# The low parts of the second feed-forward block's down-projection tiles, on VectorE instead of GpSimd

## The chip, the cores and the metric

The kernel runs on the 8 cores of one Trainium2 chip. Each core computes a slice of 128 output tokens from the same weights and does not talk to the others. The metric is the device time of the slowest core in microseconds. Engines are named as the profile names them: PE is TensorE (PEld its weight loads), DVE is VectorE, ACT is ScalarE, POOL is GpSimd, SP is SyncE, whose queue issues the weight transfers.

## What is computed

Two layers over 1024 tokens of width 1024: an RWKV-7 time mix, a feed-forward block, a sliding-window attention, and a second feed-forward block, with an RMSNorm ahead of and behind each. The part that matters here is the second feed-forward block:

```python
def swiglu_ffn(x, w_gate_up, w_down):
    h = x @ w_gate_up
    gate, up = h[..., :D_FF], h[..., D_FF:]
    return (jax.nn.silu(gate) * up) @ w_down
...
        h = swiglu_ffn(rmsnorm(x, norm_g[i, 2]), ffn_w_gate_up[i], ffn_w_down[i])
        x = x + rmsnorm(h, norm_g[i, 3])
```

`D_FF` is 2816, which is 22 blocks of 128.

## The kernel before

**Precision.** All weights are float32. PE multiplies a value as a sum of two parts: the high part is the value rounded to `fp32r`, the low part is the difference. ACT makes the high part of a weight tile (`cwh`, a 128x1024 tile, line 1403, in `c_round`). The low part (`cwl`) is `ring - cwh`, a 128x1024 subtraction with both inputs in SBUF. It is made either by DVE (line 1802, in `c_lo`) or by POOL (line 660, in `splits`). The list `pool_splits` says for each tile which of the two does it: `c_lo` returns at once for a tile that POOL has, and `wait_split` makes the reader wait on POOL's counter or on DVE's.

**The order of the tiles.** After the first stage the weights are one sequence of 512 KB tiles. In a feed-forward block this is gate 0, up 0, gate 1, up 1, down 0, gate 2, up 2, down 1 and so on: in step `f` PE multiplies gate `f`, up `f` and down `f-1`. SP loads the tiles into `ring`, which has 8 places; tile `n` is issued when the low part of tile `n-8` is made. `cwh` and `cwl` have 4 places each, and ACT rounds tile `n` once PE is done with tile `n-4`.

**One step of the second block.** Each engine works through its own program in order, and semaphores tie them.

- PE (line 679, a helper that issues every matmul): gate `f`, up `f`, down `f-1`. Each tile is 8 pairs of matmuls: `cwh` against both parts of the activations (256 columns), then `cwl` against the high part (128 columns). Ahead of down `f-1` it waits for the tile's low part and for `hhl` of block `f-1`, the hidden activations.
- DVE: adds the two halves of the gate's PSUM result into `sg` (line 1834), makes the low part of the up tile of the next step (line 1802), adds the halves of up's result into `hid` (line 1834), multiplies `sg` by `hid` into `hid` (line 1915, both inputs in SBUF, 128x128), subtracts for the low part of `hhl` (line 1919, 128x128), and makes the low part of gate `f+2` (line 1802).
- ACT: rounds up `f+1` (line 1403), computes silu of `sg` (line 1489), rounds down `f`, rounds `hid` into the high part of `hhl` (line 1496), and rounds gate `f+2`.
- POOL: the low part of down `f` (line 660), as soon as ACT has rounded it. It has nothing else to do in this block.

The first feed-forward block has the same order, but twice the tokens, so its tiles take PE longer; there POOL makes the low parts of the down tiles as well. Between blocks a function `boundary` does the norms and the residual sum on all four engines.

The functions that the change touches, with the profile's line numbers:

Of the kernel before, what the change touches and what calls it, by code (L numbers as in the profile page):

```python
# [68 lines left out]
def c_tiles():  # L69

    def ffn(L):
        seq = []
        for f in range(FT + 1):
            if f < FT:
                seq += [(f"gate{L}", f), (f"up{L}", f)]
            if f >= 1:
                seq += [(f"down{L}", f - 1)]
        return seq
    qkv = [("qkv", t) for t in (8, 9, 10, 11, 0, 1, 2, 3, 4, 5, 6, 7)]
    return ([("wo", t) for t in range(8)] + ffn(0) + qkv + [("ao", t) for t in range(8)] + ffn(1))  # L80


SEQ = c_tiles()
# [58 lines left out]
def build_program(nc, xT, wt, par, lora2, lorag, cbase, crst, cat, out):  # L142
    ctx = ExitStack()
    with ctx:
# [276 lines left out]
        POST_ALL = [e for f in range(2 * NSTEP) for e in POST_AT.get(f, ())]  # L421


        pool_splits = [k.startswith("down") or (k == "qkv" and t in (1, 3, 5, 7)) or (k == "ao" and t < 3) for k, t in SEQ]

# [9 lines left out]
        def c_hi_tile(n):  # L437
            return woh[:, EARLY[n], :] if n in EARLY else cwh[:, n % WBUF, :]

        def c_lo_tile(n):  # L440
            return wo_lo[EARLY[n]] if n in EARLY else cwl[:, n % WBUF, :]
# [81 lines left out]
        def _(pool):  # L523
# [120 lines left out]
            def boundary(i):  # L644
                lo, hi = cols_c(i)
                for m in BY_POOL:
                    pool.wait_ge(scaled, KT * i + m + 2)
                    pool.tensor_tensor(x[:, m:m + 2, lo:hi], x[:, m:m + 2, lo:hi], y[:, m:m + 2, lo:hi], ALU.add).then_inc(res_pool, 2)
                if i == 3:
                    return  # L650
                for kt in range(1, KT, 2):
                    pool.wait_ge(nhi_ready, KT * i + kt + 1)
                    pool.tensor_tensor(xhl[:, kt, 1, lo:hi], xn[:, kt, lo:hi], xhl[:, kt, 0, lo:hi].bitcast(F32),  # L653
                                       ALU.subtract).then_inc(n_odd, 1)

            def splits(part):
                for n in range(NC_TILES):
                    if pool_splits[n] and SEQ[n][0] == part:
                        pool.wait_ge(cw_hi, n + 1)
                        pool.tensor_tensor(c_lo_tile(n), ring[:, n % RING, :], c_hi_tile(n).bitcast(F32), ALU.subtract).then_inc(cw_lo_p, 1)  # L660
# [8 lines left out]
                s3 = sc[:, it, :].rearrange("p (i c) -> p i c", c=2 * P)  # L669
                pool.tensor_tensor(s3, s3, st[:, it, 5, :].unsqueeze(2).to_broadcast([P, 4, 2 * P]), ALU.mult).then_inc(p_n, 1)  # L670
            boundary(2)
            splits("down1")
            boundary(3)


# [1398 lines left out]
```

## Time and profile before

| | us |
|---|---|
| time, median of 3 runs | 1423.48 (1422.81 to 1426.14) |
| span of the profiled execution (slowest core, core 4) | 1424.3 |
| spans of the other cores in it | 1413.1 to 1420.5 |
| PE busy | 1234.4 (87%) |
| DVE busy | 891.5 (63%) |
| ACT busy | 779.5 (55%) |
| POOL busy | 462.1 (32%) |

The profiled execution has no separate time beside its span, which lies 0.8 us above the median and inside the three runs. The busy figures are means over the whole kernel, whose stages have different limits. The second feed-forward block takes some 150 us near the end, from about 1265 to 1413.5 us, and only the rows of that stretch say what the change moves.

### The profile page before, as it was taken

The numbers are of one execution on the slowest core, as the hardware profiler recorded it, in microseconds if no ns is written. First come the engines' busy times: TensorE is split into PE (matmuls) and PEld (weight loads), VectorE is DVE, ScalarE is ACT, GpSimd is POOL, SyncE is SP. The second block draws the span as 40 slices with busy tenths as digits, with TensorE's granted clock in tenths as the row PEclk, the third lists the DMA queues.
The fourth block names the chain that finished last, engine by engine and source line by source line (L and its number), as shares of the span: only waits on it lengthen the run. The fifth ranks groups of instructions, "written<-read, shape, count | busy, mean of one in ns | idle before, by whom it ended". The sixth has DMA issues, their size and how long they took to land.

```text
span 1424.3 us, 29783 instructions; the slowest of 8 cores (1413.1 to 1424.3 us)
## 1 busy us (share of the span) xinstructions
PE 1234.4 (87%) x11820; PEld 999.6 (70%) x11820; DVE 891.5 (63%) x1452; ACT 779.5 (55%) x2073; POOL 462.1 (32%) x391
## 2 busy tenths in 40 slices
PE   1867999998788888898888888999999998798886
PEld 1755666686566666666666666789999977588886
DVE  2898103323666667666767675366566577778887
ACT  2554223323777777777777777244444445454553
POOL 1375112412343434333333331213222224323333
PEclk9889999999999999999999999999999999899998
DMA  7210433412011100001110030325555533337771
GB/s 195 89 59 21 172 133 119 155 75 89 31 31 32 32 32 32 31 32 33 42 34 33 26 140 17 104 73 172 184 185 185 181 101 123 114 120 233 231 238 52
DMA packets 45175, 141.71 MB, mean 99 GB/s; under 512 B 4784, under 2 KB 6960, under 8 KB 45040
## 3 DMA queue, kind: packets, MB, share of 16 engines
q1 hardware_dynamic: 39504, 119.82, 26.5%
q0 software_dynamic: 5248, 19.34, 3.5%
q8 instruction: 96, 1.57, 0.4%
q10 hardware_dynamic: 288, 0.66, 0.2%
q14 instruction: 39, 0.32, 0.1%
HBM read 122.49 MB, written 17.30 MB: 98 GB/s over the span
## 4 chain that ended last, share of the span: by engine, by line
PE 51%; ACT 20%; DVE 20%; issue 5%; DMA 2%; POOL 2%; DVEq 0%; ACTq 0%; POOLq 0%
PE ps L679 50%; ACT Xb L1286 7%; DVE hid L1915 4%; DVE cwl L1802 3%; ACT Btk L1286 2%; ACT Ktk L1286 2%; DVE xl L1617 2%; ACT cwh L1403 2%; DVE xs L1629 2%; DMA h<-xT 1%; ACT T L1366 1%; DVE h L1606 1%; ACT rhs_sb L1324 1%; POOL xl L532 1%; PE ps L774 1%
## 5 line engine op out<-in xcount | busy, mean ns | idle before, releaser
L679 PE MATMUL ps<-xhl,cwh 128*128 128x256 f32 x1184 | 241.5, 303 | 3.2 <-POOL xhl L653 2.3
L1403 ACT ACTIVATE cwh<-ring 128x1024 fp32r<-128x1024 f32 x152 | 157.7, 1051 | 109.0 <-PE ps L679 108.8
L679 PEld LDWEIGHTS ps<-xhl,cwh 128*128 128x128 f32 x1184 | 198.2, 191 | 5.8 <-POOL xhl L653 3.4
L679 PE MATMUL ps<-xhl,cwl 128*128 128x128 f32 (+1 forms) x800 | 201.1, 251 | 0.0
L660 POOL TENSOR_TENSOR cwl<-ring,cwh 128x1024 fp32r<-128x1024 f32 x48 | 115.9, 2415 | 230.1 <-ACT cwh L1403 230.1
L1802 DVE TENSOR_TENSOR cwl<-ring,cwh 128x1024 fp32r<-128x1024 f32 x104 | 131.4, 1265 | 57.5 <-ACT cwh L1403 54.5
L1702 DVE STREAM_TRANSPOSE XTb<-ps 64x256 f32<-64x256 f32 x256 | 114.6, 448 | 64.2 <-PE ps L679 59.4
L679 PEld LDWEIGHTS ps<-xhl,cwl 128*128 128x128 f32 x800 | 153.3, 192 | 0.0
L1286 ACT ACTIVATE Xb<-ps 64x128 f32<-64x128 f32 x512 | 138.0, 269 | 20.0 <-DVE XTb L1702 15.0
L679 PE MATMUL ps<-XTb,Mh 128*64 128x128 f32 x1280 | 106.5, 285 | 39.8 <-ACT Xb L1286 35.5
L1582 DVE TENSOR_TENSOR wl<-wst,wh 128x1024 fp32r<-128x1024 f32 x27 | 37.3, 1382 | 149.1 <-ACT wh L1178 149.1
L616 POOL TENSOR_SCALAR SP<-S,pend 128x64 f32<-128x64 f32 x120 | 63.8, 531 | 203.0 <-DVE S L1722 175.2
L679 PE MATMUL ps<-hhl,cwh 128*128 128x256 f32 x528 | 107.7, 301 | 21.3 <-DVE hhl L1919 21.3
L679 PE MATMUL ps<-xh,wh 128*128 128x512 f32 (+1 forms) x296 | 99.0, 414 | 30.6 <-DVE xl L1617 26.7
L679 PEld LDWEIGHTS ps<-XTb,Mh 128*64 128x64 f32 x1280 | 70.5, 137 | 64.5 <-issue 54.8
L679 PE MATMUL ps<-Xb,Wc 128*64 128x128 f32 x1280 | 108.0, 291 | 0.1
L1696 DVE TENSOR_TENSOR Wc<-ps,cb 128x256 f32<-128x256 f32 x160 | 67.6, 423 | 64.3 <-PE ps L679 62.6
L679 PEld LDWEIGHTS ps<-hhl,cwh 128*128 128x128 f32 x528 | 88.0, 191 | 23.9 <-POOL cwl L660 23.2
L679 PEld LDWEIGHTS ps<-xh,wh 128*128 128x128 f32 x296 | 55.5, 196 | 60.3 <-issue 32.7
L679 PE MATMUL ps<-xl,wh 128*128 128x512 f32 (+1 forms) x296 | 94.5, 399 | 0.0
L679 PE MATMUL ps<-xh,wl 128*128 128x512 f32 (+1 forms) x296 | 94.1, 398 | 0.0
L679 PE MATMUL ps<-hhl,cwl 128*128 128x256 f32 (+1 forms) x352 | 88.9, 253 | 0.0
(254 smaller groups left out, 2692.9 us busy)
## 6 DMA issues: line engine op xcount, KB each, us to landing
ring<-wt SPq DMA_DIRECT2D x160, 512.0 KB, 4.3
rkv_scratch<-ost POOLq DMA_DIRECT2D x32, 512.0 KB, 2.9
wst<-wt SPq DMA_DIRECT2D x27, 512.0 KB, 3.5
T<-rkv_scratch SPq DMA_DIRECT2D x32, 256.0 KB, 3.5
kin<-rkv_scratch SPq DMA_DIRECT2D x16, 256.0 KB, 3.0
vin<-rkv_scratch SPq DMA_DIRECT2D x16, 256.0 KB, 4.6
h<-xT SPq DMA_DIRECT2D x4, 767.0 KB, 23.6
h<-xT SPq DMA_DIRECT2D x1, 1028.0 KB, 19.4
```

The lines of the kernel that those rows point to most:

```text
L616: pool.tensor_scalar(SP[:], S[:], pend[:, j % 3, f // 3:f // 3 + 1], None, ALU.mult).then_inc(sp_ready, 1)
L660: pool.tensor_tensor(c_lo_tile(n), ring[:, n % RING, :], c_hi_tile(n).bitcast(F32), ALU.subtract).then_inc(cw_lo_p, 1)
L679: return pe.matmul(o, a, b, start=start, stop=stop, skip_group_check=True)
L1286: return act.activation(dst[HD * x_:HD * x_ + HD].rearrange("q (p y) c -> q p y c", y=2)[:, :, y_, :], src[HD * y_:HD * y_ + HD].rearrange ...
L1403: act.activation(c_hi_tile(n), ring[:, n % RING, :], ACT.Copy).then_inc(cw_hi, 1)
L1582: dve.tensor_tensor(wl[:, n % 2, :], wst[:, n % 2, :], wh[:, n % 2, :].bitcast(F32), ALU.subtract).then_inc(w_split, 1)
L1617: dve.tensor_tensor(op_tile(j, kt, 1), op_whole(j, kt), op_tile(j, kt, 0).bitcast(F32), ALU.subtract).then_inc(x_even, 1)
L1629: stt(out=xs[:, kt % 4, lo:hi], in0=xx[:, kt, lo:hi], scalar=par_col(MIX + KT * MIX_ROW[j] + kt), in1=h[:, kt, lo + 1:hi + 1], op0=ALU.mul ...
L1696: dve.tensor_tensor(Wc[g][:], low, each(m_t[m]), ALU.mult).then_inc(wr[g], 1)
L1702: dve.transpose(XTb[g][hh, :, i, :], high[hh, :, :]).then_inc(xt_r[g], 1)
L1802: dve.tensor_tensor(c_lo_tile(n), ring[:, n % RING, :], c_hi_tile(n).bitcast(F32), ALU.subtract).then_inc(cw_lo, 1)
L1915: dve.tensor_tensor(hid[:, f % 2, 0:w], sg[:, f % 2, 0:w], hid[:, f % 2, 0:w], ALU.mult).then_inc(up_r, 1)
```

## The change

`pool_splits` no longer lists the tiles of `down1`, and POOL's program loses its 22 subtractions for them. `c_lo` does them on DVE instead, at the place where it was called and returned at once: for most blocks between the product (line 1915) and the subtraction for `hhl` (line 1919). What reads a down tile now waits on DVE's counter, and so does SP before it reuses the tile's place in `ring`. Nothing that is computed changes.

```diff
-        pool_splits = [k.startswith("down") or (k == "qkv" and t in (1, 3, 5, 7)) or (k == "ao" and t < 3) for k, t in SEQ]
+        pool_splits = [k == "down0" or (k == "qkv" and t in (1, 3, 5, 7)) or (k == "ao" and t < 3) for k, t in SEQ]
...
             boundary(2)
-            splits("down1")
             boundary(3)
```

One line is gone, so line 1802 is 1801 afterwards, 1834 is 1833, 1915 is 1914, and 1919 is 1918.

**DVE, one step in the middle of the block.** The rows name the line, the operation, output and inputs, the size, and the semaphores waited for (`cw_tile_used` comes from PE, `cw_hi_ready`, `silu_ready` and `hidden_hi` from ACT). Before:

```order
L1834 TENSOR_REDUCE sg<-ps 128x128 [waits cw_tile_used]
L1802 TENSOR_TENSOR cwl<-ring,cwh 128x1024 [waits cw_hi_ready]
L1834 TENSOR_REDUCE hid<-ps 128x128 [waits cw_tile_used]
L1915 TENSOR_TENSOR hid<-sg,hid 128x128 [waits silu_ready,vector_step]
L1919 TENSOR_TENSOR hhl<-hid,hhl 128x128 [waits hidden_hi]
L1802 TENSOR_TENSOR cwl<-ring,cwh 128x1024 [waits cw_hi_ready]
```

Now:

```order
L1833 TENSOR_REDUCE sg<-ps 128x128 [waits cw_tile_used]
L1801 TENSOR_TENSOR cwl<-ring,cwh 128x1024 [waits cw_hi_ready]
L1833 TENSOR_REDUCE hid<-ps 128x128 [waits cw_tile_used]
L1914 TENSOR_TENSOR hid<-sg,hid 128x128 [waits silu_ready,vector_step]
L1801 TENSOR_TENSOR cwl<-ring,cwh 128x1024 [waits cw_hi_ready]
L1918 TENSOR_TENSOR hhl<-hid,hhl 128x128 [waits hidden_hi]
L1801 TENSOR_TENSOR cwl<-ring,cwh 128x1024 [waits cw_hi_ready]
```

The low part of the down tile stands between the product and the `hhl` subtraction, with a wait of its own on ACT's rounding.

**DVE, the last two steps of the block.** Before, from the product of block 20 on:

```order
L1915 TENSOR_TENSOR hid<-sg,hid 128x128 [waits silu_ready,vector_step]
L1919 TENSOR_TENSOR hhl<-hid,hhl 128x128 [waits hidden_hi]
L1834 TENSOR_REDUCE sg<-ps 128x128 [waits cw_tile_used]
L1834 TENSOR_REDUCE hid<-ps 128x128 [waits cw_tile_used]
L1915 TENSOR_TENSOR hid<-sg,hid 128x128 [waits silu_ready,vector_step]
L1919 TENSOR_TENSOR hhl<-hid,hhl 128x128 [waits hidden_hi]
L1933 TENSOR_REDUCE y<-ps 128x2x128 [waits sum_bank_full] x3
```

Now:

```order
L1914 TENSOR_TENSOR hid<-sg,hid 128x128 [waits silu_ready,vector_step]
L1801 TENSOR_TENSOR cwl<-ring,cwh 128x1024 [waits cw_hi_ready]
L1918 TENSOR_TENSOR hhl<-hid,hhl 128x128 [waits hidden_hi]
L1801 TENSOR_TENSOR cwl<-ring,cwh 128x1024 [waits cw_hi_ready]
L1833 TENSOR_REDUCE sg<-ps 128x128 [waits cw_tile_used]
L1833 TENSOR_REDUCE hid<-ps 128x128 [waits cw_tile_used]
L1914 TENSOR_TENSOR hid<-sg,hid 128x128 [waits silu_ready,vector_step]
L1918 TENSOR_TENSOR hhl<-hid,hhl 128x128 [waits hidden_hi]
L1932 TENSOR_REDUCE y<-ps 128x2x128 [waits sum_bank_full] x3
```

Down 20 and down 21 are both made in the step of block 20, so nothing is added behind the last product.

**POOL, from the attention's probabilities to its end.** Before:

```order
L670 TENSOR_TENSOR sc<-sc,st 128x1024 [waits denominators_ready] x4
L648 TENSOR_TENSOR x<-x,y 128x2x128 [waits y_scaled] x2
L653 TENSOR_TENSOR xhl<-xn,xhl 128x128 [waits normed_hi] x4
L660 TENSOR_TENSOR cwl<-ring,cwh 128x1024 [waits cw_hi_ready] x22
L648 TENSOR_TENSOR x<-x,y 128x2x128 [waits y_scaled] x2
```

Now:

```order
L670 TENSOR_TENSOR sc<-sc,st 128x1024 [waits denominators_ready] x4
L648 TENSOR_TENSOR x<-x,y 128x2x128 [waits y_scaled] x2
L653 TENSOR_TENSOR xhl<-xn,xhl 128x128 [waits normed_hi] x4
L648 TENSOR_TENSOR x<-x,y 128x2x128 [waits y_scaled] x2
L144 UNCONDITIONAL_BRANCH
```

The 22 subtractions are gone, and POOL has no instruction between the boundary ahead of the block and the one behind it.

## Rows read from the trace of the kernel before

**Rows 1.** Stretches: us, each engine's busy us, PE's clock, DMA share, GB/s.

```profile
1310.00:1340.00 30.00, 24.72 (x208) 24.12 (x208) 25.01 (x26) 14.86 (x22) 11.22 (x5) 1.00 0.76 236
1340.00:1370.00 30.00, 25.77 (x219) 25.29 (x218) 25.44 (x27) 16.02 (x24) 9.56 (x4) 1.00 0.77 232
```

**Rows 2.** Waits, 1264 to 1414: waiter and releaser, total us, times, longest us.

```profile
ACT hhl L1496 <- DVE hid L1915: 55.4, 21, 2.7
PEld ps L679 <- POOL cwl L660: 23.2, 19, 2.0
PE ps L679 <- DVE hhl L1919: 21.3, 20, 1.9
DVE cwl L1802 <- ACT cwh L1403: 12.4, 19, 0.7
DVE hhl L1919 <- ACT hhl L1496: 7.9, 21, 0.4
```

**Rows 3.** Timeline of one step, without PE: start us, us, engine, line, operation, [idle before].

```profile
1319.92 1.22 DVE L1802 TENSOR_TENSOR cwl<-ring,cwh 128x1024 fp32r<-128x1024 f32 x1 [0.66 <-ACT cwh L1403]
...
1321.07 0.42 DVE L1834 TENSOR_REDUCE sg<-ps 128x128 f32<-128x256 f32 x1
...
1321.40 1.22 DVE L1802 TENSOR_TENSOR cwl<-ring,cwh 128x1024 fp32r<-128x1024 f32 x1
...
1321.73 1.04 ACT L1403 ACTIVATE cwh<-ring 128x1024 fp32r<-128x1024 f32 x1
...
1322.53 0.42 DVE L1834 TENSOR_REDUCE hid<-ps 128x128 f32<-128x256 f32 x1
...
1322.85 2.39 POOL L660 TENSOR_TENSOR cwl<-ring,cwh 128x1024 fp32r<-128x1024 f32 x1 [4.40 <-ACT cwh L1403]
...
1322.98 2.41 DVE L1915 TENSOR_TENSOR hid<-sg,hid 128x128 f32<-128x128 f32 x1
...
1325.43 0.31 ACT L1496 ACTIVATE hhl<-hid 128x128 fp32r<-128x128 f32 x1 [2.65 <-DVE hid L1915]
1325.64 1.99 ACT L1403 ACTIVATE cwh<-ring 128x1024 fp32r<-128x1024 f32 x2
1325.77 0.29 DVE L1919 TENSOR_TENSOR hhl<-hid,hhl 128x128 fp32r<-128x128 f32 x1 [0.38 <-ACT hhl L1496]
...
1326.72 1.23 DVE L1802 TENSOR_TENSOR cwl<-ring,cwh 128x1024 fp32r<-128x1024 f32 x1 [0.65 <-ACT cwh L1403]
```

**Rows 4.** Line 1915 alone: duration ns min/median/max, first and last start us.

```profile
L1915 DVE TENSOR_TENSOR hid<-sg,hid x22: 899/2407/2411, 1271.3 to 1408.5; 128x128 f32<-128x128 f32 x22
```

**Rows 5.** Timeline of the first step: up 0 starts, the first product, down 0 starts.

```profile
1268.25 0.33 PE L679 MATMUL ps<-xhl,cwh 128*128 128x256 f32 x1
...
1269.65 2.40 POOL L660 TENSOR_TENSOR cwl<-ring,cwh 128x1024 fp32r<-128x1024 f32 x1 [1.74 <-ACT cwh L1403]
...
1271.30 0.90 DVE L1915 TENSOR_TENSOR hid<-sg,hid 128x128 f32<-128x128 f32 x1 [0.58 <-ACT sg L1489]
...
1272.18 1.22 DVE L1802 TENSOR_TENSOR cwl<-ring,cwh 128x1024 fp32r<-128x1024 f32 x1
...
1273.32 0.28 DVE L1919 TENSOR_TENSOR hhl<-hid,hhl 128x128 fp32r<-128x128 f32 x1
...
1273.52 0.42 DVE L1834 TENSOR_REDUCE sg<-ps 128x128 f32<-128x256 f32 x1
...
1273.80 0.33 PE L679 MATMUL ps<-hhl,cwh 128*128 128x256 f32 x1
```

**Rows 6.** Timeline: the first matmul of down 20 and of down 21.

```profile
1407.71 0.36 PE L679 MATMUL ps<-hhl,cwh 128*128 128x256 f32 x1 [1.06 <-DVE hhl L1919]
...
1411.60 0.36 PE L679 MATMUL ps<-hhl,cwh 128*128 128x256 f32 x1 [1.86 <-DVE hhl L1919]
```

**Rows 7.** A stretch with 8 tile loads in flight, columns as in the first group.

```profile
828.00:830.00 2.00, 2.00 (x66) 1.86 (x63) 1.78 (x6) 1.03 (x5) 0.88 (x2) 1.00 1.04 418
```

**Rows 8.** Landing of the tile loads issued from 1230 to 1410.

```profile
DMA to landing us min/median/max: 3.1/4.5/5.9
```

## Prediction, made before the changed kernel was run

> **What bounds the kernel now.** The change touches 150 us of 1424, so I first read what each engine does in that stretch. In the middle of the second feed-forward block PE is busy 82 to 86% at full clock, DVE 83 to 85%, ACT about half, POOL a third, and the DMA engines 76% [rows 1]. No engine is full, so a cycle of waits sets the pace, and a table of waits tells who closes it. PE waits 20 times for `hhl` from DVE, 21.3 us in all, ACT waits 55.4 us for DVE's product, and DVE waits only for short ACT steps that follow its own product [rows 2]. So DVE leads and PE follows.
>
> The timeline of one step shows the cycle [rows 3]. From one gate subtraction (1319.92) to the next (1326.72) it is 6.80 us: 1.15 to the reduction of `sg`, 0.33 to the subtraction of the up tile, 1.13 to the reduction of `hid`, 0.45 to the product, 2.45 until ACT can round `hhl`, 0.21 to ACT's rounding of the next gate tile, 1.08 until DVE may subtract it. The waits are alike from step to step: 20 of PE's make 21.3 us, the one shown in full below is 1.06 [rows 2, 6].
>
> Now the reader should look at the product: a 128x128 multiplication takes 2.41 us, while the `hhl` subtraction of the same size takes 0.29 [rows 3]. Beside it POOL's subtraction runs from 1322.85 to 1325.24, and the product ends at 1325.39. The first product tells the same with other numbers: it starts at 1271.30, POOL's subtraction ends at 1272.05, and the product ends at 1272.20 after only 0.90 us [rows 5]. So the product's length is not its own: it ends 0.15 us after POOL ends, wherever it began. Its median is 2407 ns and its shortest 899 [rows 4]. The DVE reductions that overlap POOL's subtraction read PSUM and stay at 0.42.
>
> The Trainium skill, "SBUF — State Buffer", section "SBUF: two separate sides", has a rule for this: a DVE instruction with two SBUF inputs and a GpSimd instruction that reads SBUF take the same port pair as a lock for a whole instruction, and the later one is blocked. The trace agrees, by the two pairs of end times above. By this rule the product would take 0.3 us as soon as POOL is silent; without the rule, 2.4 us could be its own price, which is a rival below.
>
> **What PE needs by itself.** PE goes from up 0 (1268.25) through gate 1 and up 1 to down 0 (1273.80) without a wait [rows 5]: 5.55 us for three tiles, 1.85 per tile. A step has three tiles, so PE's own step is 5.55 us.
>
> **The change, part by part.**
>
> Removed: 22 POOL subtractions of 2.39 us. POOL's time is worth nothing by itself, but what it does to the product is. The unblocked product isn't in the trace. Lower bound: the 0.28 us of the `hhl` subtraction, the same size with two SBUF inputs. Upper bound: 2.41, all its own. I take 0.29, since the first product, 0.90 long with 0.75 of it beside POOL, already excludes anything above 0.90.
>
> Added: 22 DVE subtractions, which cost 1.14 us each until the next instruction starts (1272.18 to 1273.32, [rows 5]). 20 of them stand between the product and the `hhl` subtraction. There they delay `hhl`, and behind it the gate subtraction.
>
> DVE's cycle afterwards has two ways from the product's start to the gate subtraction. Through DVE: product 0.29 less the 0.07 by which the next instruction overlaps it, 1.14 for the new subtraction, 0.20 for `hhl` (1273.32 to 1273.52, [rows 5]), so 1.56. Through ACT: 0.29 + 0.04 + 0.21 + 1.08, so 1.62. The longer counts. With the other pieces, 1.15 + 0.33 + 1.13 + 0.45, the cycle is 4.68 us. That is 0.87 less than PE's 5.55. So PE becomes the bound, and the new subtraction is hidden behind PE's work; with POOL still blocking the product it would not be.
>
> The new waits. The subtraction of down `f` waits for ACT's rounding, which may start when PE is done with up `f` and takes 1.04 [rows 3]. Behind it DVE has queued `hhl`, and PE waits for that. Counted from the end of up `f`: about 1.1 for the rounding, 1.2 for the subtraction, 0.3 for `hhl`, so ready at 2.6. PE comes to down `f` after down `f-1`, gate `f+1` and up `f+1`, at 5.55. The slack is 2.9 us. ACT has three roundings of 1.04 and two short steps of 0.31 in a step, under 4 us of 5.55.
>
> SP's queue now waits for DVE where it waited for POOL. Three tiles of 512 KB in 5.55 us are 283 GB/s; the block runs at 232 to 236 with the engines 76% busy, which scales to some 305 at full share [rows 1]. The other end is the 418 GB/s of a stretch with eight tile loads in flight [rows 7]. Both are above 283. A load is issued when the tile eight places ahead is split, and is wanted eight tiles later less some 2.5 us, so after 8 x 1.85 - 2.5 = 12.3 us; loads land in 4.5 us, 5.9 at most [rows 8]. I cost the feed at nothing.
>
> The ends of the block. Down 21 is now split one step early, inside DVE's slack, so nothing follows the last product but `hhl`. That takes 0.45 + 0.29 + 0.31 + 0.3 plus small gaps, some 1.5 us after up 21, and PE has down 20 (1.85) to do meanwhile. So the stop of 1.86 us ahead of down 21 [rows 6] goes too. Ahead of up 0 nothing changes: those waits belong to the norm.
>
> **The sum.** Between the first matmul of down 0 (1273.80) and that of down 20 (1407.71) lie 133.91 us [rows 5, 6]; 20 steps at 5.55 need 111.0. Saved: 22.9. From down 20 to down 21 it is 3.89 us [rows 6] and needs 1.85. Saved: 2.0. Together 24.9. What lies behind down 21 is only moved. Against the profile's 1424.3 this gives 1399.4; against the median of 1423.5 it gives **1398.5 us**.
>
> **The rivals.**
>
> (a) The feed becomes the bound. For it: 283 GB/s for 110 us is more than any stretch of this block holds, and all eight cores ask for it at once. Against it: the 418 GB/s of the stretch with eight loads [rows 7]. If the loads sustain only 265, a step takes 1.57 MB / 265 = 5.94 us, 0.39 more than PE's, over 20 steps 8 us: 1406.5. It decides below 283.
>
> (b) The product keeps some other cost or DVE a gap that I don't see. The cycle is the product plus 4.39, so up to 1.16 us the product is free, and each 0.1 above costs 20 x 0.1 = 2 us. At 1.4 it gives 1403.5. The 0.90 of the first product speaks against it.
>
> (c) Slower than before: the 2.41 us are the product's own price, and its end beside POOL's is chance. Then DVE stays the bound. The product's start to the gate subtraction would be 2.41 + 1.33 = 3.74 through ACT, as now, so the steps don't change. But the last two blocks do: from product 20 to product 21 DVE would need 2.34 + 1.14 + 0.20 + 1.15 + 0.33 + 0.45 = 5.6 us, where the waits of now leave about 3.9 (the distance of down 20 and down 21 [rows 6]). That is 1.7 more: 1425.2. It decides as soon as the product alone takes over 2.3 us. The Trainium skill, "Perfetto Trace Analysis", section "Optimizing Scalar/DVE Operations", advises to offload DVE to another engine when it is saturated, and adds that between GpSimd and DVE this might not help; its first half speaks for this rival, since DVE is 84% busy here, its second half against. The row with the product of 0.90 us decides for the second.
>
> (d) The edit has no effect. The listing of the order shows that it does what it says, so I leave it 1 in 100.
>
> **How the numbers follow.** Forecast 0.80, its own range 1396.5 to 1400.5 (the medians of runs scatter by a us or two, and PE's 1.85 is good to 0.01, or 0.7 us over the block). Rival (a) 0.07, 1401 to 1407. Rival (b) 0.06, 1400.5 to 1410. Rival (c) 0.04, 1424 to 1426. Rival (d) 0.01, and 0.02 for what I don't think of on the slow side. The range 1396 to 1403 takes in the forecast and the near halves of (a) and (b). A measurement of this kernel can tell about 0.3%, or 4.3 us, from no change. Faster: forecast, (a) and (b), 0.93. Same: (c) and (d), 0.05, since 1425 is within 0.3%. Slower by more: 0.02.
>
> **What the changed profile would show.** The product at 0.28 to 0.3 us, 22 times, with POOL idle in the block. DVE with 66 subtractions of 1.22 in it. The waits of PE for `hhl` and for a low part gone, new waits of DVE for PE's tiles in their place, ahead of the reductions. Steps of 5.55 us, PE near 100% busy from about 1268 to 1389, DMA near 283 GB/s. The block 25 us shorter on every core. Wrong would be: a product above 1.2 us (b, c), ACT's rounding waiting for loads with steps of 5.6 to 6 us (a), or PE still waiting for `hhl`, which would put a mistake into my count from up `f` to `hhl`.

## The result and the profile after

| | before | changed |
|---|---|---|
| first comparison: median | 1424.8 us | 1402.2 us |
| repeat in paired rounds: median | 1425.4 us | 1400.7 us |
| ratio, first comparison | | 0.984 (0.9821 to 0.9858) |
| ratio, repeat | | 0.9825 (0.9801 to 0.9849) |
| profiled execution: its time / its span | | 1400.8 / 1398.8 us |
| PE, DVE, POOL busy in the profiled execution | 1234, 892, 462 us | 1229, 873, 409 us |

The ratios leave out executions in which one die ran at a lower clock; the medians hold them (without them 1402.1 us for the changed kernel in the first comparison, and 1424.8 us before in the repeat). Both intervals contain the forecast of 0.9825, and the repeat's ratio is that number.

The middle of the second feed-forward block, in the columns of the stretches of before [rows 1]:

```profile
1310.00:1340.00 30.00, 30.00 (x262) 30.00 (x261) 25.84 (x39) 19.88 (x27) 0.00 (x0) 1.00 0.85 286
1340.00:1370.00 30.00, 30.00 (x262) 30.00 (x261) 25.93 (x39) 20.05 (x28) 0.00 (x0) 1.00 0.86 289
```

PE went from 25 to 30 of 30 us, POOL to nothing. DVE hardly moved, 25.9 in place of 25.0 to 25.4: it lost the held products and gained the subtractions. The DMA engines moved 286 and 289 GB/s in place of 236 and 232.

The waits of the block, as in [rows 2]:

```profile
ACT cwh L1402 <- PE ps L678: 35.6, 58, 2.2
DVE cwl L1801 <- ACT cwh L1402: 14.4, 40, 0.6
...
ACT sg L1488 <- DVE sg L1833: 2.3, 2, 1.6
ACT hhl L1495 <- DVE hid L1914: 2.0, 2, 1.4
```

PE's two long waits are gone from the list, and ACT's 55.4 us for the product are 2.0. The direction has turned: ACT now waits 58 times for a place that PE frees, and DVE waits behind ACT.

One step of DVE's timeline, beside the step in [rows 3]:

```profile
1319.31 0.42 DVE L1833 TENSOR_REDUCE hid<-ps 128x128 f32<-128x256 f32 x1
...
1319.76 0.29 DVE L1914 TENSOR_TENSOR hid<-sg,hid 128x128 f32<-128x128 f32 x1
1320.03 1.23 DVE L1801 TENSOR_TENSOR cwl<-ring,cwh 128x1024 fp32r<-128x1024 f32 x1
...
1321.17 0.29 DVE L1918 TENSOR_TENSOR hhl<-hid,hhl 128x128 fp32r<-128x128 f32 x1
...
1321.87 1.22 DVE L1801 TENSOR_TENSOR cwl<-ring,cwh 128x1024 fp32r<-128x1024 f32 x1 [0.42 <-ACT cwh L1402]
...
1323.02 0.42 DVE L1833 TENSOR_REDUCE sg<-ps 128x128 f32<-128x256 f32 x1
...
1323.72 1.23 DVE L1801 TENSOR_TENSOR cwl<-ring,cwh 128x1024 fp32r<-128x1024 f32 x1 [0.29 <-ACT cwh L1402]
1324.87 0.42 DVE L1833 TENSOR_REDUCE hid<-ps 128x128 f32<-128x256 f32 x1
...
1325.32 0.29 DVE L1914 TENSOR_TENSOR hid<-sg,hid 128x128 f32<-128x128 f32 x1
```

The product takes 0.29 us in place of 2.41. From product to product it is 5.56 us, PE's own step, and DVE stands idle twice in it, 0.42 and 0.29 us. The 22 products, beside the row of before [rows 4]:

```profile
L1914 DVE TENSOR_TENSOR hid<-sg,hid x22: 291/293/294, 1271.7 to 1386.0; 128x128 f32<-128x128 f32 x22
```

From the first to the last start it is 114.3 us, where it was 137.2. On all eight cores the figure is 137.1 or 137.2 before and 114.2 or 114.3 after, so this is the sharpest measure of the block, and I use it below as the **block length**. PE's side, its first matmul of up 0 and its last pair of down 21:

```profile
1268.68 0.33 PE L678 MATMUL ps<-xhl,cwh 128*128 128x256 f32 x1
...
1388.79 0.34 PE L678 MATMUL ps<-hhl,cwh 128*128 128x256 f32 x1
```

That is 120.1 us. Before, up 0 started at 1268.25 and down 21 at 1411.60 [rows 5, 6], and its last pair seven pairs of 0.23 later, so 145.0. The gain in PE's stretch is 24.9 us, and the prediction's sum was 24.9.

The two profiled spans differ by 25.5 us, 1424.3 and 1398.8. The block gives 24.9 of them, it starts 0.4 us later in the changed kernel, and the stretch behind its last matmul is 1.1 us shorter, 9.6 in place of 10.7. That last piece is PE's clock. The norm behind the block has 16 matmuls on PE, here before and after, in the columns of [rows 1]:

```profile
1413.60:1417.30 3.70, 3.62 (x17) 3.42 (x16) 2.89 (x11) 1.29 (x4) 0.00 (x0) 0.55 0.00 0
...
1389.10:1391.70 2.60, 2.56 (x18) 2.08 (x16) 2.56 (x10) 1.26 (x4) 0.00 (x0) 1.00 0.00 0
```

Before, the mean granted clock was 0.55 there, near the lower of its two levels (1.2 of 2.4 GHz), and the 16 matmuls took 3.62 us; afterwards it was 1.00 and they took 2.50. PE had stood still for 1.06 and 1.86 us shortly before [rows 6]. Three of the eight cores of before were slowed here, with 10.2 to 10.7 us behind the block, and the slowest core was one of them; the other five have 9.2 to 9.7 us. So the waits alone don't bring it, and what does is not shown.

### The profile page after: what moved, and what is told of

It reads as the page before. It is cut to its first block, busy times and chain, and to the rows that moved or that the text cites. A ratio compares the mean times of both kernels' runs of the same rounds, so it can differ in the third digit from the quotient of the medians.

```text
span 1398.8 us, 29783 instructions; the slowest of 8 cores (1387.7 to 1398.8 us)
## 1 busy us (share of the span) xinstructions
PE 1229.4 (88%) x11820; PEld 997.0 (71%) x11820; DVE 872.8 (62%) x1474; ACT 783.9 (56%) x2073; POOL 409.0 (29%) x369
## 4 chain that ended last, share of the span: by engine, by line
PE 60%; ACT 19%; DVE 14%; issue 4%; DMA 2%; POOL 2%; DVEq 0%; ACTq 0%; POOLq 0%
PE ps L678 59%; ACT Xb L1285 8%; ACT Btk L1285 2%; ACT Ktk L1285 2%; DVE xl L1616 2%; DVE xs L1628 2%; DMA h<-xT 1%; ACT T L1365 1%; DVE h L1605 1%; ACT rhs_sb L1323 1%; POOL xl L532 1%; ACT SA L1326 1%; PE ps L773 1%; DVE wl L1581 1%; DVE Mh L1683 1%
## 5 line engine op out<-in xcount | busy, mean ns | idle before, releaser
L1801 DVE TENSOR_TENSOR cwl<-ring,cwh 128x1024 fp32r<-128x1024 f32 x126 | 158.5, 1259 | 59.5 <-ACT cwh L1402 56.5
L660 POOL TENSOR_TENSOR cwl<-ring,cwh 128x1024 fp32r<-128x1024 f32 x26 | 63.3, 2434 | 140.0 <-ACT cwh L1402 140.0
```

The lines of the kernel that those rows point to most:

```text
L1801: dve.tensor_tensor(c_lo_tile(n), ring[:, n % RING, :], c_hi_tile(n).bitcast(F32), ALU.subtract).then_inc(cw_lo, 1)
```

## The experiments

All times are compared with runs of the kernel before on the same chip. The step and the block length are read from each run's own profile.

**1. The changed kernel again**, unchanged, to tell a gain of 25 us from the 22.6 us between the medians of the first comparison.

> The changed kernel once more, in paired rounds, to see whether the gain is the 25 us of the block or the 22.6 us between the two medians. If all that changed is the block (steps of 5.55 us in place of 6.79, and the stop ahead of down 21 gone), the ratio to the kernel before is 0.9825, 24.9 us less. If something ahead of or behind the block gives 2 us back, it is 0.984, and the stretch from the last matmul of the block to the end, 10.8 us before, is longer.

Measured: 1400.7 against 1425.4 us, ratio 0.9825 (0.9801 to 0.9849), block length 114.2 or 114.3 on all cores. The interval holds 0.984 as well, so the times don't tell the two readings apart. The profile does: the block length is unchanged, and from the block's last matmul to the end it is 9.5 to 9.8 us on all eight cores, not more than before. So the first reading holds. What scatters lies ahead of the block: the first product of the first feed-forward block starts between 956 and 969 us, depending on core and execution, in both kernels, and from that block's last product to the first of the second block it is 123 to 127 us. The slowest of eight such cores makes the time.

**2. The low parts made by nobody.** POOL silent, DVE without the 22 subtractions.

```diff
-                if n >= NC_TILES or pool_splits[n]:
+                if n >= NC_TILES or pool_splits[n] or SEQ[n][0] == "down1":
                     return
...
-            if pool_splits[n]:
+            if SEQ[n][0] == "down1":
+                eng.wait_ge(cw_hi, n + 1)
+            elif pool_splits[n]:
...
-                eng.wait_ge(cw_lo, n + 1 - sum(pool_splits[:n + 1]))
+                eng.wait_ge(cw_lo, n + 1 - sum(pool_splits[:n + 1]) - sum(k == "down1" for k, _ in SEQ[:n + 1]))
```

> The low parts of the 22 down tiles are made by nobody: PE multiplies by what lies in the buffer, so this part of the computation is left out. POOL is silent, DVE has 22 subtractions less than in the changed kernel. Theory (PE is the bound, and the new subtractions lie in DVE's slack): the product takes 0.29 us, the step stays at 5.55 us, and the time is that of the changed kernel within 1 us. Rival (the new subtractions still cost something, and the whole gain of a silent POOL is larger): faster than the changed kernel by 2 us or more. Rival (the 2.41 us were the product's own price): product 2.4 us, time as before the change.

Measured: 1400.1 us, ratio 0.9822 (0.9799 to 0.9845), block length 114.2 or 114.3. DVE's load in a stretch of 30 us, same columns as above:

```profile
1280.00:1310.00 30.00, 30.00 (x261) 30.00 (x261) 19.23 (x32) 19.80 (x27) 0.00 (x0) 1.00 0.88 286
```

DVE does 19.2 us of work in place of 26, and PE is no faster. So the 22 added subtractions cost nothing, and a silent POOL is worth nothing beyond what the change got.

**3. The changed kernel with POOL at work beside it.** POOL subtracts on buffers that nobody needs, at the same trigger.

```diff
+        pool_own = sem("pool_step")
...
             boundary(2)
+            for f in range(FT):
+                pool.wait_ge(cw_hi, SEQ.index(("down1", f)) + 1)
+                pool.tensor_tensor(sc[:, 0, :], sc[:, 1, :], sc[:, 2, :], ALU.subtract).then_inc(pool_own, 1)
+                pool.wait_ge(pool_own, f + 1)
             boundary(3)
```

> The changed kernel, but POOL still does 22 subtractions of 128x1024, on buffers that nobody needs, each released by the same rounding as before. Nobody waits for them. Theory (POOL's instruction blocks any DVE instruction with two SBUF inputs until it ends): each step again has some DVE instruction of over 2 us, DVE's cycle is 4.68 us plus up to 2.1, so steps of 6.3 to 6.8 us and a time of 1414 to 1426. Rival (what helped is that PE, or SP, waits for DVE's counter in place of POOL's, not POOL's silence): steps of 5.55 us and the time of the changed kernel.

Measured: 1429.1 us, ratio 1.0038 (1.0009 to 1.0066), block length 141.0 or 141.1. Two extracts of its timeline, the first step and one in the middle:

```profile
1272.67 1.23 DVE L1806 TENSOR_TENSOR cwl<-ring,cwh 128x1024 fp32r<-128x1024 f32 x1 [0.28 <-ACT cwh L1407]
1272.71 3.43 POOL L675 TENSOR_TENSOR sc<-sc 128x1024 f32<-128x1024 f32 x1 [1.74 <-ACT cwh L1407]
...
1274.37 1.93 DVE L1919 TENSOR_TENSOR hid<-sg,hid 128x128 f32<-128x128 f32 x1
...
1320.51 2.38 POOL L675 TENSOR_TENSOR sc<-sc 128x1024 f32<-128x1024 f32 x1 [4.47 <-ACT cwh L1407]
1320.57 2.46 DVE L1919 TENSOR_TENSOR hid<-sg,hid 128x128 f32<-128x128 f32 x1
1322.95 1.21 DVE L1806 TENSOR_TENSOR cwl<-ring,cwh 128x1024 fp32r<-128x1024 f32 x1
```

The product is long again, 2.46 us, and ends 0.14 us after POOL's subtraction. Nobody waits for this POOL work, so its only effect is the blocking, and it takes back the whole gain and 4 us more. The first step shows the lock from the other side: DVE's subtraction was 0.04 us ahead, and POOL's took 3.43 us, 1.05 more than its 2.38. Whoever starts first goes on, and the other waits. My expectation of 6.3 to 6.8 us per step and at most 1426 us was too low: the step is 6.85 us. This run is also the kernel that rival (c) described, a product of 2.4 us with DVE's new work behind it. It is slower than before the change, as the rival had it, by 0.4% where it had 0.1%.

**4. The same with a memset**, which writes and reads nothing.

```diff
-                pool.tensor_tensor(sc[:, 0, :], sc[:, 1, :], sc[:, 2, :], ALU.subtract).then_inc(pool_own, 1)
+                pool.memset(sc[:, 0:3, :], 0.0).then_inc(pool_own, 1)
```

> As the run with POOL's subtractions beside DVE, but each is a memset of 128x3072, some 2.7 us by the one of this size in the profile, which writes SBUF and reads nothing. If only POOL's reads block DVE, the product stays at 0.29 us and the time is that of the changed kernel within 1 us. If any use of SBUF by POOL blocks it, DVE has an instruction of over 2 us in each step, and the time is 1414 to 1426 as with the subtractions.

Measured: 1402.6 and 1398.7 us in the two executions that the ratio of 0.9827 (0.9791 to 0.9862) rests on, block length 114.2 or 114.3. From its timeline, the first step and one in the middle:

```profile
1271.89 2.67 POOL L675 MEMSET sc<- 128x3072 f32 x1 [1.71 <-ACT cwh L1407]
...
1273.56 0.29 DVE L1919 TENSOR_TENSOR hid<-sg,hid 128x128 f32<-128x128 f32 x1
...
1321.86 1.23 DVE L1806 TENSOR_TENSOR cwl<-ring,cwh 128x1024 fp32r<-128x1024 f32 x1
...
1321.94 2.67 POOL L675 MEMSET sc<- 128x3072 f32 x1 [2.89 <-ACT cwh L1407]
...
1323.00 0.28 DVE L1923 TENSOR_TENSOR hhl<-hid,hhl 128x128 fp32r<-128x128 f32 x1
```

The memset is a little longer than a subtraction. In the first step the product starts 1.67 us into it and takes 0.29 us. In the middle of the block the product is just ahead of it, and two other DVE instructions with two SBUF inputs lie beside it at full speed. So POOL's write doesn't block DVE's reads.

**5. The kernel before, with POOL's subtraction in quarters.**

```diff
-                        pool.tensor_tensor(c_lo_tile(n), ring[:, n % RING, :], c_hi_tile(n).bitcast(F32), ALU.subtract).then_inc(cw_lo_p, 1)
+                        for c in range(0, T, NA if part == "down1" else T):
+                            w = NA if part == "down1" else T
+                            ins = pool.tensor_tensor(c_lo_tile(n)[:, c:c + w], ring[:, n % RING, c:c + w],
+                                                     c_hi_tile(n)[:, c:c + w].bitcast(F32), ALU.subtract)
+                        ins.then_inc(cw_lo_p, 1)
```

> The kernel before, where POOL keeps the down tiles of the second block, but makes each low part in four subtractions of 128x256 in place of one of 128x1024. POOL does the same work. Theory (the block lasts for one POOL instruction): a DVE instruction is held for at most one quarter, some 0.65 us, so the product takes 0.3 to 0.9 us, DVE's cycle is at most 0.9 + 4.39 = 5.3 us, PE is the bound with 5.55 and the time is 1398 to 1404, the gain of the change with POOL still at work. Rival (POOL's total work in the step is what DVE pays for): product near 2.4 us, time as before.

Measured: block length 116.2 or 116.3, and 1405.5 us for the profiled execution. The ratio of 0.989 has a wide interval (0.9844 to 0.9943), since it rests on two executions, of 1405.5 and 1415.6 us. From the timeline:

```profile
1323.08 2.92 POOL L662 TENSOR_TENSOR cwl<-ring,cwh 128x256 fp32r<-128x256 f32 x4 [2.79 <-ACT cwh L1407]
1323.20 0.76 DVE L1919 TENSOR_TENSOR hid<-sg,hid 128x128 f32<-128x128 f32 x1
...
1324.34 0.37 DVE L1923 TENSOR_TENSOR hhl<-hid,hhl 128x128 fp32r<-128x128 f32 x1 [0.38 <-ACT hhl L1500]
...
1325.29 1.79 DVE L1806 TENSOR_TENSOR cwl<-ring,cwh 128x1024 fp32r<-128x1024 f32 x1 [0.58 <-ACT cwh L1407]
```

POOL does the same work as before the change, and the product is held for one quarter only. So the hold lasts for one POOL instruction, not for POOL's work. My expectation of 5.55 us per step and 1398 to 1404 us was too good: the step is 5.72, since the last quarter also holds the gate subtraction, 1.79 in place of 1.23. I had counted only the product. With both holds DVE's cycle is the prediction's 4.39 + 0.76 + 0.56 = 5.71, so here DVE still leads, by a little.

**6. The kernel before, with the product reading PSUM.**

```diff
-                            own.link(two_parts(hid[:, f % 2, 0:w], o[:, 0:2 * w]))
+                            own.link(two_parts(o[:, 2 * w:3 * w], o[:, 0:2 * w]))
...
-                            dve.tensor_tensor(hid[:, f % 2, 0:w], sg[:, f % 2, 0:w], hid[:, f % 2, 0:w], ALU.mult)
+                            dve.tensor_tensor(hid[:, f % 2, 0:w], sg[:, f % 2, 0:w], o[:, 2 * w:3 * w], ALU.mult)
```

> The kernel before, but DVE's sum of up's two halves is put back into the PSUM bank, so that the product reads one input from SBUF and one from PSUM. POOL works as before. Theory (an instruction is blocked only if both inputs come from SBUF): the product takes 0.3 to 0.45 us beside POOL's subtraction. The next instruction with two SBUF inputs, the hhl subtraction, then starts while POOL is at work and ends 0.15 us after it. The gate subtraction follows 1.3 us earlier than before, so steps of 5.55 us and a time of 1399 to 1404. Rival (any DVE instruction that reads SBUF is blocked): product 2.4 us as before, 1424.

Measured: 1400.6 us, ratio 0.9825 (0.9806 to 0.9844), block length 114.2 or 114.3, the gain of the change with all of POOL's work left in place. From the timeline, the first step and one in the middle:

```profile
1271.26 2.39 POOL L660 TENSOR_TENSOR cwl<-ring,cwh 128x1024 fp32r<-128x1024 f32 x1 [1.74 <-ACT cwh L1403]
...
1272.91 0.29 DVE L1915 TENSOR_TENSOR hid<-sg,ps 128x128 f32<-128x128 f32 x1 [0.57 <-ACT sg L1489]
...
1321.22 0.29 DVE L1915 TENSOR_TENSOR hid<-sg,ps 128x128 f32<-128x128 f32 x1
1321.24 2.40 POOL L660 TENSOR_TENSOR cwl<-ring,cwh 128x1024 fp32r<-128x1024 f32 x1 [3.14 <-ACT cwh L1403]
...
1321.89 1.90 DVE L1919 TENSOR_TENSOR hhl<-hid,hhl 128x128 fp32r<-128x128 f32 x1 [0.38 <-ACT hhl L1496]
```

The product and POOL's subtraction run side by side. In the first step the product starts 1.65 us after POOL and takes 0.29 us, so it isn't held. In the middle it is 0.02 us ahead, and POOL takes 2.40 us as always, where a hold would have made it some 0.27 us longer. So it doesn't hold POOL either. The hold moved to the `hhl` subtraction, 1.90 in place of 0.29, where it fits into DVE's slack.

**7. One more DVE subtraction per step**, to measure the slack.

```diff
                             c_lo(n + WBUF)
+                            if L == 1:
+                                own.link(dve.tensor_tensor(sc[:, 0, :], sc[:, 1, :], sc[:, 2, :], ALU.subtract))
```

> The changed kernel with one more DVE subtraction of 128x1024 in each step of the second block, on buffers that nobody needs, behind the gate subtraction, and DVE waits for its end. It measures the slack that the prediction gave DVE, 0.87 us per step. With that slack the cycle is 4.68 + 1.22 + some 0.05 = 5.95 us, 0.40 over PE's 5.55, so 20 steps cost 8 us more than the changed kernel: 1408 to 1409. If DVE has a slack of over 1.3 us, nothing is lost. If it had none, it costs 1.27 x 20 = 25 us.

Measured: 1408.4 us, ratio 0.9882 (0.9865 to 0.99), block length 121.8 or 121.9, which is 7.6 more than the changed kernel. From its timeline, the products of two steps that follow each other:

```profile
1323.18 0.29 DVE L1914 TENSOR_TENSOR hid<-sg,hid 128x128 f32<-128x128 f32 x1
...
1329.12 0.29 DVE L1914 TENSOR_TENSOR hid<-sg,hid 128x128 f32<-128x128 f32 x1
```

The step is 5.94 us, forecast 5.95. DVE's slack of 0.87 us per step, worked out blind from the rows of before, is right to some hundredths.

**8. The same edit in the first feed-forward block.**

```diff
-        pool_splits = [k == "down0" or (k == "qkv" and t in (1, 3, 5, 7)) or (k == "ao" and t < 3) for k, t in SEQ]
+        pool_splits = [(k == "qkv" and t in (1, 3, 5, 7)) or (k == "ao" and t < 3) for k, t in SEQ]
...
-            splits("down0")
```

> The same edit for the first feed-forward block too: its 22 down tiles also go to DVE, and POOL is silent there. POOL's subtractions hold DVE instructions there as well (the hhl subtraction takes up to 2.4 us in that block), but PE is busy for 30.0 of 30 us in the stretch from 1100 to 1130 before the change. Theory (a block costs nothing where PE is the bound): the time of the changed kernel within 1 us. Rival (a silent POOL is worth something wherever it holds DVE): faster by several us.

Measured: 1400.7 us (1399.2, 1400.0, 1401.4 and 1408.0), ratio 0.9835 (0.9805 to 0.9864). A stretch of the first block in the kernel before, in the same columns as above, has PE busy throughout:

```profile
1100.00:1130.00 30.00, 30.00 (x253) 30.00 (x252) 17.69 (x15) 13.10 (x18) 7.23 (x3) 1.00 0.58 190
```

The `hhl` subtraction of the first block, grouped by line and form, in the changed kernel:

```profile
L1918 DVE TENSOR_TENSOR hhl<-hid,hhl 128x256 fp32r<-128x256 f32 x22 | 49.3, 2243 | 20.8 <-ACT hhl L1495 20.8
```

and in this run:

```profile
L1917 DVE TENSOR_TENSOR hhl<-hid,hhl 128x256 fp32r<-128x256 f32 x22 | 9.2, 419 | 0.0
```

40 us of holding gone, and the distance from the first to the last product of that block stays at 178.5 or 178.6 us. The same blocking, 1.8 us per step here against 2.1 in the second block, is worth 25 us where DVE leads and nothing where PE does.

**9. Two further moves in the attention**, on top of the change: the low parts of the four query tiles, the products that norm the probabilities, and both.

```diff
-        pool_splits = [k == "down0" or (k == "qkv" and t in (1, 3, 5, 7)) or (k == "ao" and t < 3) for k, t in SEQ]
+        pool_splits = [k == "down0" or (k == "ao" and t < 3) for k, t in SEQ]
...
-            splits("qkv")
```

> The changed kernel, and the low parts of the four query tiles that POOL makes also go to DVE. In the profile of the changed kernel POOL's four subtractions there hold DVE instructions: two small sums at 2.52 us and two rope products at 2.00 and 1.57, which are 0.3 to 0.6 when free, and one subtraction at 1.81 in place of 1.23. That is some 5.5 us of holding, against 4 x 1.14 = 4.6 us of added DVE work, and DVE leads in this stretch. Theory (DVE's sum decides where DVE is the bound): within 2 us of the changed kernel, since the two nearly cancel. If a silent POOL is always worth it: 3 us or more faster.

```diff
-                dve.reciprocal(st[:, it, 5, :], st[:, it, 4, :]).then_inc(den_r, 1)
+                own.link(dve.reciprocal(st[:, it, 5, :], st[:, it, 4, :]))
+                s3 = sc[:, it, :].rearrange("p (i c) -> p i c", c=2 * P)
+                dve.tensor_tensor(s3, s3, st[:, it, 5, :].unsqueeze(2).to_broadcast([P, 4, 2 * P]), ALU.mult).then_inc(p_n, 1)
```

> The changed kernel, and the four products that norm the attention's probabilities (128x1024, two SBUF inputs) are computed on DVE, behind the reciprocal, in place of POOL. PE waits 6.8 us in four pieces for POOL's, which take 1.89 to 2.78 us. On DVE one should take 1.2 us, so each comes 0.7 to 1.5 us earlier if DVE is free, and DVE is then 1.2 us later with what follows: between 3 us faster and 1 us slower than the changed kernel, likeliest 1 to 2 us faster.

> The changed kernel with both further moves, the query tiles' low parts and the probabilities' products, on DVE. If the two are independent, the sum of their two differences from the changed kernel: 0 to 4 us faster.

Measured: ratios 0.9805 (0.9786 to 0.9824), 0.9817 (0.9801 to 0.9833) and 0.9801 (0.9771 to 0.9831). All three intervals overlap that of the changed kernel, 0.9801 to 0.9849. The distance from the last product of the first block to the first of the second is sharper: 124.3 us on the mean of 16 cores of the changed kernel, 122.7 with the query tiles moved, 124.0 with the probabilities, 123.0 with both. The ten profiled executions of this document that leave this stretch alone, this pair among them, have means of 123.7 to 125.1 and no core below 122.9, so the query tiles' gain, some 1.6 us, stands out, and the probabilities' 0.3 doesn't. The first expectation holds, within 2 us. The second, likeliest 1 to 2 us faster, isn't borne out. Both together give 1.3, inside the third's 0 to 4. With the probabilities moved, PE waits for the product on DVE as long as it did for POOL's, 7.3 us in four pieces where it was 6.8:

```profile
PE ps L1118 <- DVE sc L1983: 7.3, 4, 3.4
```

DVE's timeline of that run has its instructions one behind the other from 1216 to 1235 us, so the products stand in a queue. A faster engine that is busy with other work when its turn comes gives nothing.

## Why the prediction was right, and where it was not

- **What bounds the block**: DVE led through a product that POOL held. Right, shown by the runs with POOL silent (2), beside (3), in quarters (5) and with the product's input moved (6): the product's length follows POOL's instruction, not POOL's work nor who is waited for.
- **The product unblocked**, taken at 0.29 us: 0.293.
- **DVE's cycle of 4.68 us and 0.87 us of slack**: right, by the run with an extra subtraction, 5.94 us against 5.95.
- **PE's step of 5.55 us**: 5.55 to 5.56.
- **The feed costs nothing**: right, at 286 to 289 GB/s with the DMA engines 85 to 86% busy. The low end of my bound, 305 GB/s, was too low: 286 / 0.85 gives 336.
- **The ends**: the stop ahead of down 21 is gone. Sum 24.9 forecast; 24.9 measured in PE's stretch, and 24.6 between the medians of the repeat. "What lies behind down 21 is only moved" missed the 1.1 us that PE's clock took from the slowest core before.
- **The absolute time**, 1398.5: 1400.7 in the repeat and 1402.2 in the first comparison. Both are inside the stated range of 1396 to 1403, but above the forecast's own 1396.5 to 1400.5, where rivals (a) and (b) were given their times, and neither happened: the steps are 5.55 us and the product 0.29. What was off is the base and its scatter, not a term of the block. I took 1423.5 of three runs, while the comparisons since have medians of 1424.8, 1425.4, 1425.7 and 1427.3 for the kernel before. That is wider than the "us or two" that I allowed, and that the absolute time still fell into the range is in part luck. I also read the closeness of a span of 1424.3 and a median of 1423.5 as if the two were the same measure; in every execution on record 1.7 to 2.2 us lie outside the longest span, as in 1400.8 with a span of 1398.8.
- **The waits that replace the old ones**: wrong in detail. I forecast DVE waiting for PE ahead of its reductions. There is one such wait of 1.0 us. ACT waits for PE to free a place (35.6 us, 58 times), and DVE waits for ACT ahead of its subtractions (14.4 us, 40 times). PE's pace reaches DVE through the four places of `cwh`, since the rounding, and so the subtraction, of tile `n` can't start before PE is done with tile `n-4`, and DVE's slack is used up there before it comes to the reductions.
- **Rival (c)** was priced too low: 1.7 us over before, where the kernel of that kind (3) is 4 us over. In it the step is 6.85 us, not 6.79, and the first step pays for DVE's longer way too, 5.1 us from the first to the second product where it was 4.1. The last step is 5.8 us where it was 4.0, close to the rival's 5.6 against 3.9.
- **Rival (b)** at a product of 1.4 us is 0.24 us over the free 1.16, which over 20 steps is 4.8 us: 1403.3, not 1403.5.
- **The page on SBUF** of the Trainium skill ("SBUF — State Buffer", section "SBUF: two separate sides") says that the lock falls to whoever starts first and only against a GpSimd instruction that reads SBUF. Both halves are in the traces: POOL's 3.43 us when DVE was 0.04 us ahead (3), and the memset that holds nobody (4).

## What to carry to other kernels

A VectorE instruction that is several times longer than its shape asks for, and that ends just behind a GpSimd instruction, is not slow but held: compare it with another of the same shape. The cure is any of three that gave 20 to 25 us here: give GpSimd's work to VectorE, cut GpSimd's instruction into pieces, or let one of the held instruction's inputs come from PSUM. Ask first who leads in the stretch. The same holding cost 25 us in one block and nothing in the other, where TensorE was full; and what it is worth is bounded by the step of the engine that is next, here TensorE's 5.55 us.

## What the runs showed of the hardware

- A GpSimd subtraction of 128x1024 and a VectorE instruction with two SBUF inputs exclude each other in both directions: a held VectorE instruction of 128x128 ends 0.14 to 0.16 us after GpSimd's end, and GpSimd's took 3.43 in place of 2.38 us when VectorE was first.
- A GpSimd memset of 2.67 us beside VectorE instructions with two SBUF inputs costs them nothing: 1.23, 0.28 and 0.29 us.
- A VectorE product with one input in PSUM neither is held nor holds: 0.29 us, begun 1.65 us after a GpSimd subtraction of 2.39 or 0.02 us ahead of one of 2.40.
- Four GpSimd subtractions of 128x256 in a row take 2.92 us with VectorE in between, against 2.39 for one of 128x1024, and VectorE gets its turn between two of them.
- The same 16 matmuls of 128x128 took 3.62 us at a granted clock of 0.55 and 2.50 us at 1.00.
